# Unread products in three waits of TensorE at the end of a mixture-of-experts stage

## The chip, the cores and the metric

The kernel runs on one core of one Trainium2 chip. The metric is the device time of one execution, in microseconds. The median of three runs of the kernel before is 1942.1 us (1941.19 to 1943.78).

## The reference, cut to what matters

Two layers over 512 positions of width 1024, in float32. Each layer is a mixer (layer 0: dilated attention beside a convolution; layer 1: retention) and then a mixture of experts: 32 SwiGLU experts of hidden width 512, each position going to two of them.

```python
h = x
for layer in range(DEPTH):
    u = rms_norm(h, mix_norm[layer])
    h = h + mixer(u, ...)                  # even_mixer, then odd_mixer
    h = h + hierarchical_moe(rms_norm(h, ffn_norm[layer]), ...)
return rms_norm(h, final_norm)

# hierarchical_moe, for each block of rows that chose expert e:
hid = silu(xblk @ w_gate[e]) * (xblk @ w_up[e])
y = hid @ w_down[e]                        # then times the row's gate, summed by token
```

## The kernel before, in words

The positions lie in four tiles of 128 (q = 0 to 3). Each large product is made of three passes with operands split into a high and a low part (w_hi, w_lo, uT_hi, uT_lo); ScalarE (ACT) makes the high part of each 1 MB half of a weight block, VectorE (DVE) the low part. Each engine's order of work is written out by hand, and semaphores tie them. PSUM has 8 banks; `plan_banks` deals them out in a fixed order. `open_bank(name)` on PE waits until the readers of a bank's earlier use have given it back (`bank_free`), and the consumers wait for `bank_full`.

**The end of a mixture-of-experts stage.** The outputs of the first 30 experts go to DRAM by rows and come back as rows by token, and DVE adds them to h (L1845). The outputs of the last two experts stay on the chip. ACT and DVE split them (`keep_y`, ACT L1370 and DVE L1836), and PE brings them to their tokens by products with a 0/1 matrix: `last_rows(q, half, i)` (L964, L965), i being which of the two experts. PE first runs i = 0 for both halves of tile 0, then waits for the last expert's rows (`y_act` and `y_dve`), then runs the rest: for each tile q and each half, i = 0 (unless it is done) and i = 1. Tile q, half s, has bank 2q + s. That is 4 products ahead of the wait and 28 behind it.

**What DVE does with them.** In its order: for tile 0 the two adds of PSUM to h (L1935), for tile 1 the same; in layer 0 then the low part of half 0 of the next stage's weights (`split_lo`, L638), then `norm(2, 0)`, which writes the normed tile 0 to xs (L1524, L1527); for tile 2 two adds, `norm(2, 1)`, `copy_rows(2, 0)` (L1539, the low parts of tile 0's transposes; it waits for the transposes on PE and for ACT's high parts, L1208); for tile 3 two adds, `norm(2, 2)`, `copy_rows(2, 1)`. Each add of half s of tile q gives bank 2q + s back.

**What PE does next, in layer 0.** `norm_tile(2, q)` waits for the normed tile (`xs_ready`), and for each half of it opens a bank and makes four transposes with the identity into it (L785). By the bank plan the two halves of tile 0 have banks 4 and 5, those of tile 1 banks 6 and 7, of tile 2 banks 0 and 1, of tile 3 banks 2 and 3: so tile 0's transposes need banks that DVE's adds of tile 2 give back, and tile 1's need those of tile 3. The stage's first product block follows (`dense_half`, L776 to L778), with the transposes of the next tile ahead of each tile's group of 12 products: transposes 0, transposes 1, products 0, transposes 2, products 1, and so on. After layer 1 there is only the final norm, which PE has no part in.

`square` holds five 128x128 constant matrices in float32: `square[:, 0]` is the identity and `square[:, 1]` is all ones.

Of the kernel before, what the change touches and what calls it, by code (L numbers as in the profile page):

```python
# [28 lines left out]
P = 128  # L29
# [35 lines left out]
ARENA = 55168  # L65
EMPTY = 4096.0
BY_ROWS = EXPERTS - 2


def shape_constants():  # L70
# [186 lines left out]
def trunk_kernel(nc, x, even_w_in, even_w_out, odd_w_in, odd_w_out, expert_w_gate, expert_w_up, expert_w_down,  # L257
                 gains, conv_w, conv_p, router_w, router_b, c_square, c_tab_a, c_tab_r, c_slot, c_small, out):
    banks = plan_banks()
# [22 lines left out]
    with ExitStack() as ctx:  # L282
# [3 lines left out]
        psum = ctx.enter_context(nc.psum_tensor("psum", [P, 8, 512], F32))  # L286
# [6 lines left out]
        def place(name, shape, dt=F32, at=None):  # L293

            size = int(np.prod(shape[1:])) // (2 if dt == BF16 else 1)
            if at is None:
                at, top[0] = top[0], top[0] + (size + 7) // 8 * 8
            assert at + size <= ARENA, name
            return nc.alloc_sbuf_tensor_at(name, shape, dt, offset=base + 4 * at)[tuple([slice(None)] * len(shape))]
# [10 lines left out]
        square = place("square", [P, 5, P])  # L310
# [271 lines left out]
        def last_product(n):  # L582

            if n < moe_start[0]:
                kind, c = even_blocks[n]
                name = ("out0", c, 3) if kind == "w_out" else \
                    {"pair0": ("val", 1), "pair1": ("val", 3), 0: ("proj", "q", 3), 1: ("proj", "k", 3), 2: ("v", 3)}[c]
            else:
                kind, hd = odd_blocks[n - first_odd]
                name = {"qk": ("qk", hd, 3), "wo": ("out1", hd, 1, 3), "v": ("rv", hd, 3), "g": ("rg", hd, 3)}[kind]  # L590
            bank, _, full = banks.at(*name)
            return bank_full[bank], full
# [8 lines left out]
        def half_used(n, half):  # L601

            if half:
                return last_product(n)
            if n in half_count:
                return first_half, half_count[n]
            bank, _, full = banks.at("out1", odd_blocks[n - first_odd][1], 0, 3)
            return bank_full[bank], full
# [158 lines left out]
        def _(pe):  # L767
            def open_bank(*name):
                b, u, _ = banks.at(*name)
                if u:  # L770
                    pe.wait_ge(bank_free[b], u)
                return psum[:, b], bank_full[b]
# [4 lines left out]
                nc.tensor.matmul(dst, still[1], moving[0], start=False, stop=False)  # L777
                return nc.tensor.matmul(dst, still[0], moving[1], start=False, stop=stop)  # L778

            def norm_tile(n, q):  # L780
                pe.wait_ge(xs_ready, TILES * n + q + 1)
                for half in range(2):
                    dst, full = open_bank("norm", n, q, half)
                    for j in range(4):
                        mm = nc.tensor.transpose(dst[:, j * P:(j + 1) * P],  # L785
                                                 xs[:, q * DM + 4 * half + j:(q + 1) * DM:KC], ident)
                    mm.then_inc(full, 1)
# [21 lines left out]
            def dense_half(n, half, names, x_hi, x_lo, channels_out, norm=None, tiles=None, ends=True, chunks=None):  # L809

                pe.wait_ge(lo_ok[half], dense[n] + 1)
                hi, lo = parts(half)
                for i in tiles or range(len(names)):
                    name = names[i]
                    if half == 0:
                        dst, full = open_bank(*name)
                    else:  # L820
                        b, _, _ = banks.at(*name)
                        dst, full = psum[:, b], bank_full[b]
                    c = slice(i * P, (i + 1) * P)
                    for j in range(4):
                        if j == 0 and norm is not None:
                            if not channels_out:
                                copied(pe, "norm", norm, i, half)
                            elif i == 0:
                                for q in range(TILES):
                                    copied(pe, "norm", norm, q, half)  # L830
                        if chunks is not None and i == 0:
                            pe.wait_ge(chunks, j + 1)
                        w = (hi[:, j], lo[:, j])
                        x = (x_hi[:, 4 * half + j], x_lo[:, 4 * half + j])
                        if channels_out:
                            mm = product(dst, [a[:, c] for a in w], x, half + j == 0, half * j == 3)
                        else:
                            mm = product(dst, [a[:, c] for a in x], w, half + j == 0, half * j == 3)
                    if half:
                        mm.then_inc(full, 1)  # L840
                if not half and ends:
                    mm.then_inc(first_half, 1)
# [47 lines left out]
            def moe(layer):  # L890
# [3 lines left out]
                dst, full = open_bank("logits", layer)  # L894
# [5 lines left out]
                dst, full = open_bank("pos", layer)  # L900
                pe.wait_ge(chosen, layer + 1)
                pe.wait_ge(count_ok, layer + 1)
                for q in range(TILES):
                    for t in range(q + 1):
                        nc.tensor.matmul(dst[:, q * EXPERTS:(q + 1) * EXPERTS], before if t == q else ones, both[:, t],
                                         start=(t == 0), stop=(t == q))
                for t in range(TILES):
                    mm = nc.tensor.matmul(dst[:, TILES * EXPERTS:(TILES + 1) * EXPERTS], ones, both[:, t],
                                          start=(t == 0), stop=(t == TILES - 1))
                mm.then_inc(full, 1)  # L910
                dst, full = open_bank("table", layer)
                pe.wait_ge(placed, 2 * layer + 1)
                for k in range(TOPK * TILES):
                    mm = nc.tensor.matmul(dst[:, 0:EXPERTS], oh[:, k, 0:P], rows[:, k], start=(k == 0),
                                          stop=(k == TOPK * TILES - 1))
                mm.then_inc(full, 1)
                dst, full = open_bank("slot_gate", layer)
                pe.wait_ge(placed, 2 * layer + 2)
                for k in range(TOPK * TILES):
                    mm = nc.tensor.matmul(dst[:, 0:2], oh[:, k, 0:P].bitcast(F32), last_gates[:, k], start=(k == 0),  # L920
                                          stop=(k == TOPK * TILES - 1))
# [38 lines left out]
                def last_rows(q, half, i):  # L960
                    b, _, _ = banks.at("last", layer, q, half)
                    slots = to_token[i][0:FIRST, q * P:(q + 1) * P]
                    c = slice(half * 512, (half + 1) * 512)
                    nc.tensor.matmul(psum[:, b], slots, last_hi[i][0:FIRST, c], start=(i == 0), stop=False)  # L964
                    return nc.tensor.matmul(psum[:, b], slots, last_lo[i][0:FIRST, c], start=False, stop=(i == 1))  # L965
# [8 lines left out]
                with pe.If(most > FIRST):  # L974
                    m = over[layer]
                    pe.wait_ge(m.lists, 1)
                    for c in range(1, SLOT_TILES):
                        for k in range(TOPK * TILES):
                            mm = nc.tensor.matmul(psum[:, 7, c * EXPERTS:(c + 1) * EXPERTS],
                                                  oh[:, k, SLOT_AT[c]:SLOT_AT[c] + P], rows[:, k],  # L980
                                                  start=(k == 0), stop=(k == TOPK * TILES - 1))
                    mm.then_inc(m.table, 1)
                    for c in range(1, SLOT_TILES):
                        with pe.Fori(0, EXPERTS) as e:
                            n = e + (EXPERTS * (c - 1) + 1)
# [20 lines left out]
                pe.wait_ge(m.y_dve, past + EXPERTS)  # L1006
                last_rows(0, 0, 0)
                last_rows(0, 1, 0)
                pe.wait_ge(m.y_act, past + EXPERTS + 1)
                pe.wait_ge(m.y_dve, past + EXPERTS + 1)  # L1010
                for q in range(TILES):
                    for half in range(2):
                        if q:
                            last_rows(q, half, 0)
                        _, full = open_bank("last", layer, q, half)
# [55 lines left out]
            for n in range(len(units) + VALUE_LAG):  # L1071
                if AHEAD <= n < len(units):
                    scores(n)
                if n in (CONV_AT + 2, CONV_AT + 8):
                    dst, full = open_bank("cmean" if n == CONV_AT + 2 else "cvar")
# [3 lines left out]
                if 0 <= m < len(units):  # L1079
                    q, hd = units[m]  # L1080
                    dst, full = open_bank("PT", (q, hd))
# [5 lines left out]
                if m >= 0:  # L1087
                    q, hd = units[m]
                    if hd == 0:
                        o_dst, _ = open_bank("O", q)  # L1090
# [8 lines left out]
            n = block_no[("even", "w_out", 0)]  # L1099
# [14 lines left out]

            n = block_no[("odd", "v", 0)]
            names = [("rv", 0, q) for q in range(TILES)]
            norm_tile(2, 0)
            for q in range(TILES):
                if q < TILES - 1:
                    norm_tile(2, q + 1)  # L1120
                dense_half(n, 0, names, uT_hi, uT_lo, False, 2, tiles=(q,), ends=(q == TILES - 1))
            dense_half(n, 1, names, uT_hi, uT_lo, False, 2)

# [382 lines left out]
        def _(dve):  # L1506
# [221 lines left out]
            def route(layer):  # L1728
# [25 lines left out]
                for k in range(TOPK):  # L1754
# [21 lines left out]
                gates = gate.rearrange("p k q -> p (k q)")  # L1776
                V.tensor_tensor(last_gates, chosen_all.rearrange("p k q n -> p (k q) n")[:, :, BY_ROWS:],
                                gates.unsqueeze(2).broadcast_to([P, TOPK * TILES, 2]), ALU.mult).then_inc(placed, 1)
# [4 lines left out]
                dve.wait_ge(index_ok, layer + 1)  # L1783
                V.tensor_copy(slot_token, index[:, 0, BY_ROWS:, 0])
                V.tensor_reduce(in_last, chosen_all.rearrange("p k q n -> p (k q) n")[:, :, BY_ROWS:], AX.X, ALU.add)
                V.scalar_tensor_tensor(out=gate_late, in0=rank, scalar=float(FIRST), in1=gates, op0=ALU.is_ge, op1=ALU.mult)
# [282 lines left out]
        def _(pool):  # L2069
# [13 lines left out]
            def gather(m, e, b):  # L2083

                G.indirect_dma_start(x_e[0:FIRST, b], None, xs_dram,  # L2085
                                     bass.IndirectOffsetOnAxis(ap=index[0:FIRST, 0, e, 0:1], axis=0),
                                     bounds_check=SEQ - 1, oob_is_err=False).then_inc(m.gathered[b], 16)
# [25 lines left out]
            for layer in range(DEPTH):  # L2113
# [8 lines left out]
                def landed_y(e):  # L2122

                    pool.wait_ge(m.scattered[e % 2], 16 * ((BY_ROWS * layer + e) // 2 + 1))
                    pool.sem_inc(m.y_free, 1)
# [3 lines left out]
                for e in range(EXPERTS):  # L2129
                    if e < EXPERTS - 2:  # L2130
                        pool.wait_ge(m.xT_psum, past + e + 1)
                        gather(m, e + 2, e % 2)
                    if 0 < e <= BY_ROWS:
                        pool.wait_ge(m.y_act, past + e + 1)
# [50 lines left out]
```

## Time and profile before

| | us |
|---|---|
| median of three runs | 1942.1 |
| the profiled execution, its own time | 1944.06 |
| span of its trace, first to last instruction | 1942.3 |
| PE busy | 1856.5 (96%) |
| DVE busy | 1477.1 (76%) |
| ACT busy | 1091.1 (56%) |
| mean granted TensorE clock | 0.973 of full |

Times in the rows are from the start of the span. The first mixture-of-experts stage ends near 882 us and the second at the end of the span. A matmul row's duration reaches from its start to its modelled end and overlaps the next one's, so what one product costs in a dense stretch is the distance of two starts: at full clock a 128x512 one is listed with 0.39 us, and starts follow each other by 0.23. PEclk is the granted clock: 1.00 is 2.4 GHz, 0.50 is 1.2 GHz, and a figure between them is a mean over a stretch that has both. A row of busy time by stretch gives the stretch and its length, then the busy time and the number of records of PE, of its weight loads (PEld), of DVE, ACT and POOL, and last PEclk, the DMA share and GB/s. A full float32 product shows as two matmul records; a transpose, or a product of split parts, as one.

### The profile page before, as it was taken

Reading aid. Unit: us, or ns where it says so; the run is one execution under the profiler, and the core shown is the slowest. Engines: PE = TensorE matmul, PEld = TensorE weight load, DVE = VectorE, ACT = ScalarE, POOL = GpSimd, SP = SyncE. Lnnn points to the kernel's source line nnn. Section 1 sums busy time; section 2 is a strip of 40 time slices with the busy share of each in tenths; the row PEclk is TensorE's granted clock in tenths of the full one; section 3 lists DMA queues with packets and bytes.
Section 4 is the critical chain, followed back from the end, with each engine's and each line's share of the span. In section 5 each row is a group of like instructions: output and inputs, shape, how many; then the busy total and the mean of one; then the engine's idle time right before and its main releaser. Section 6 shows DMA issues by size and latency. Waiting matters only on the chain.

```text
span 1942.3 us, 22709 instructions
## 1 busy us (share of the span) xinstructions
PE 1856.5 (96%) x8559; PEld 1390.9 (72%) x8565; DVE 1477.1 (76%) x1387; ACT 1091.1 (56%) x1059; POOL 267.9 (14%) x136
## 2 busy tenths in 40 slices
PE   6999979999999999999999999996999999999997
PEld 5876766777777777767787777784777777777775
DVE  4899657898989889895443535365889889888988
ACT  4225535777777777754221212234677777777774
POOL 0030001212221221200000000000122222222210
PEclk8999889999999999998999999997999999999998
DMA  7421037999999999994222222214899999999995
GB/s 264 174 87 44 17 140 263 359 366 361 369 375 370 367 367 370 367 348 164 92 80 87 87 87 87 87 44 172 329 370 372 369 366 360 365 365 364 368 372 201
DMA packets 77389, 494.93 MB, mean 255 GB/s; under 512 B 14745, under 2 KB 27033, under 8 KB 52624
## 3 DMA queue, kind: packets, MB, share of 16 engines
q1 hardware_dynamic: 60368, 467.68, 63.6%
q0 software_dynamic: 13888, 16.26, 2.5%
q10 hardware_dynamic: 3072, 10.18, 1.4%
q8 instruction: 38, 0.62, 0.1%
q14 instruction: 23, 0.19, 0.0%
HBM read 492.53 MB, written 34.08 MB: 271 GB/s over the span
## 4 chain that ended last, share of the span: by engine, by line
PE 87%; DVE 6%; issue 2%; ACT 2%; DMA 2%; SPq 0%; ACTq 0%; DVEq 0%; POOLq 0%
PE psum L857 12%; PE psum L858 12%; PE psum L862 12%; PE psum L776 8%; PE psum L777 8%; PE psum L778 8%; PE psum L879 6%; PE psum L880 6%; PE psum L883 6%; PE psum L846 3%; PE psum L1166 2%; DVE xs L1572 2%; PE psum L871 1%; DVE w_lo L651 1%; PE psum L785 1%
## 5 line engine op out<-in xcount | busy, mean ns | idle before, releaser
L651 DVE TENSOR_TENSOR w_lo<-raw,w_hi 128x2048 fp32r<-128x2048 f32 x384 | 863.2, 2289 | 138.4 <-ACT w_hi L661 136.7
L661 ACT ACTIVATE w_hi<-raw 128x2048 fp32r<-128x2048 f32 x384 | 713.8, 1911 | 29.7 <-DMA raw<-in_expert_w_up 18.8
L857 PE MATMUL psum<-w_hi,uT_hi 128*96 128x512 f32 x1024 | 406.6, 397 | 8.3 <-DVE uT_lo L1812 8.3
L858 PE MATMUL psum<-w_hi,uT_lo 128*96 128x512 f32 x1024 | 403.8, 394 | 0.0
L632 ACT ACTIVATE w_hi<-raw 128x2048 fp32r<-128x2048 f32 x46 | 87.8, 1913 | 345.1 <-PE psum L778 342.9
L862 PE MATMUL psum<-w_lo,uT_hi 128*96 128x512 f32 x1024 | 278.4, 394 | 0.0
L638 DVE TENSOR_TENSOR w_lo<-raw,w_hi 128x2048 fp32r<-128x2048 f32 x46 | 105.3, 2290 | 211.8 <-ACT w_hi L632 208.1
L2091 POOL DMA_INDIRECT y_dram<-y_e,index x60 | 131.4, 2190 | 823.7 <-DVE y_e L1829 782.9
L857 PEld LDWEIGHTS psum<-w_hi,uT_hi 128*96 128x96 f32 x1024 | 168.5, 165 | 75.0 <-DVE uT_lo L1812 9.3
L862 PEld LDWEIGHTS psum<-w_lo,uT_hi 128*96 128x96 f32 x1024 | 166.2, 162 | 70.4
L2085 POOL DMA_INDIRECT x_e<-xs_dram,index x64 | 120.0, 1875 | 699.1 <-DVE index L1805 643.2
L858 PEld LDWEIGHTS psum<-w_hi,uT_lo 128*96 128x96 f32 x1024 | 166.7, 163 | 66.6
L879 PE MATMUL psum<-w_hi,uT_hi 128*96 128x512 f32 x512 | 205.5, 401 | 5.6 <-DVE uT_lo L1818 5.6
L880 PE MATMUL psum<-w_hi,uT_lo 128*96 128x512 f32 x512 | 202.1, 395 | 0.0
L776 PE MATMUL psum<-w_hi,uT_hi 128*128 128x512 f32 x352 | 139.7, 397 | 1.4 <-DVE h L1972 1.4
L883 PE MATMUL psum<-w_lo,uT_hi 128*96 128x512 f32 x512 | 138.5, 392 | 0.0
L777 PE MATMUL psum<-w_hi,uT_lo 128*128 128x512 f32 x352 | 138.0, 392 | 0.0
L778 PE MATMUL psum<-w_lo,uT_hi 128*128 128x512 f32 x352 | 137.9, 392 | 0.0
L1347 ACT ACTIVATE uT_hi<-psum 128x384 fp32r<-128x384 f32 x128 | 56.0, 490 | 139.2 <-PE psum L846 139.2
L879 PEld LDWEIGHTS psum<-w_hi,uT_hi 128*96 128x96 f32 x512 | 85.0, 166 | 37.0 <-DVE uT_lo L1818 5.9
L883 PEld LDWEIGHTS psum<-w_lo,uT_hi 128*96 128x96 f32 x512 | 82.9, 162 | 35.1
L776 PE MATMUL psum<-uT_hi,w_hi 128*128 128x512 f32 x256 | 102.2, 399 | 4.8 <-DVE w_lo L638 4.8
(212 smaller groups left out, 2270.2 us busy)
## 6 DMA issues: line engine op xcount, KB each, us to landing
raw<-in_expert_w_gate SPq DMA_DIRECT2D x64, 2048.0 KB, 9.9
raw<-in_expert_w_up SPq DMA_DIRECT2D x64, 2048.0 KB, 11.0
raw<-in_expert_w_down SPq DMA_DIRECT2D x64, 2048.0 KB, 10.0
raw<-in_odd_w_in SPq DMA_DIRECT2D x8, 2048.0 KB, 8.6
raw<-in_odd_w_in SPq DMA_DIRECT2D x8, 1024.0 KB, 8.2
raw<-in_odd_w_out SPq DMA_DIRECT2D x4, 2048.0 KB, 7.8
raw<-in_even_w_in SPq DMA_DIRECT2D x3, 2048.0 KB, 10.3
raw<-in_even_w_in SPq DMA_DIRECT2D x4, 1024.0 KB, 12.4
```

Source lines behind the costliest of these rows:

```text
L651: nc.vector.tensor_tensor(part(w_lo[b]), src, part(w_hi[b]).bitcast(F32), ALU.subtract).then_inc(m.lo[b], 1)
L661: nc.scalar.activation(part(w_hi[b]), src, ACT.Copy).then_inc(m.hi[b], 1)
L776: nc.tensor.matmul(dst, still[0], moving[0], start=start, stop=False)
L777: nc.tensor.matmul(dst, still[1], moving[0], start=False, stop=False)
L778: return nc.tensor.matmul(dst, still[0], moving[1], start=False, stop=stop)
L857: nc.tensor.matmul(psum[0:r, bank], xeT_hi[:, c, 0:r], hi[:, j], start=(half + j == 0), stop=False)
L858: nc.tensor.matmul(psum[0:r, bank], xeT_lo[:, c, 0:r], hi[:, j], start=False, stop=False)
L862: mm = nc.tensor.matmul(psum[0:r, bank], xeT_hi[:, c, 0:r], lo[:, j], start=False, stop=(half * j == 3))
L879: nc.tensor.matmul(psum[0:r, 5 + half], hidT_hi[:, j, 0:r], hi[:, j], start=(j == 0), stop=False)
L880: nc.tensor.matmul(psum[0:r, 5 + half], hidT_lo[:, j, 0:r], hi[:, j], start=False, stop=False)
L883: mm = nc.tensor.matmul(psum[0:r, 5 + half], hidT_hi[:, j, 0:r], lo[:, j], start=False, stop=(j == HC - 1))
L2091: G.indirect_dma_start(y_dram, bass.IndirectOffsetOnAxis(ap=index[0:FIRST, 0, e, 1:2], axis=0), y_e[0:FIRST, b], None, bounds_check=TOPK * ...
```

## The change

A helper `warm(dst, times)` issues `times` products of the ones by the identity, both 128x128 float32, into the first 128 columns of a PSUM bank. Nothing reads the result: the next products into that bank begin with start=True and overwrite it. It is called at three places: with 8 in `moe(layer)`, in both layers, between the first `last_rows` and the wait for the last expert's rows, into the bank of tile 1, half 0; with 12 at the head of `norm_tile(2, 0)`; and with 8 at the head of `norm_tile(2, 1)`. The bank in `norm_tile` comes from a call of `open_bank`, which is evaluated as the argument of `warm`, so every `norm_tile` now waits for its first bank ahead of its wait for `xs_ready`, also where it issues no products.

```diff
--- before.py
+++ after.py
@@ -65,6 +65,7 @@
 ARENA = 55168
 EMPTY = 4096.0
 BY_ROWS = EXPERTS - 2
+WARM = (8, 12, 8)
 
 
 def shape_constants():
@@ -777,7 +778,13 @@
                 nc.tensor.matmul(dst, still[1], moving[0], start=False, stop=False)
                 return nc.tensor.matmul(dst, still[0], moving[1], start=False, stop=stop)
 
-            def norm_tile(n, q):
+            def warm(dst, times):
+
+                for _ in range(times):
+                    nc.tensor.matmul(dst[:, 0:P], square[:, 1], square[:, 0], start=True, stop=True)
+
+            def norm_tile(n, q, fillers=0):
+                warm(open_bank("norm", n, q, 0)[0], fillers)
                 pe.wait_ge(xs_ready, TILES * n + q + 1)
                 for half in range(2):
                     dst, full = open_bank("norm", n, q, half)
@@ -1006,6 +1013,7 @@
                 pe.wait_ge(m.y_dve, past + EXPERTS)
                 last_rows(0, 0, 0)
                 last_rows(0, 1, 0)
+                warm(psum[:, banks.at("last", layer, 1, 0)[0]], WARM[0])
                 pe.wait_ge(m.y_act, past + EXPERTS + 1)
                 pe.wait_ge(m.y_dve, past + EXPERTS + 1)
                 for q in range(TILES):
@@ -1114,10 +1122,10 @@
 
             n = block_no[("odd", "v", 0)]
             names = [("rv", 0, q) for q in range(TILES)]
-            norm_tile(2, 0)
+            norm_tile(2, 0, WARM[1])
             for q in range(TILES):
                 if q < TILES - 1:
-                    norm_tile(2, q + 1)
+                    norm_tile(2, q + 1, 0 if q else WARM[2])
                 dense_half(n, 0, names, uT_hi, uT_lo, False, 2, tiles=(q,), ends=(q == TILES - 1))
             dense_half(n, 1, names, uT_hi, uT_lo, False, 2)
```

## Rows read from the trace of the kernel before

**Rows 1.** The page: busy time of the engines; the chain that ended last, by engine.

```profile
PE 1856.5 (96%) x8559; PEld 1390.9 (72%) x8565; DVE 1477.1 (76%) x1387; ACT 1091.1 (56%) x1059; POOL 267.9 (14%) x136
...
PE 87%; DVE 6%; issue 2%; ACT 2%; DMA 2%; SPq 0%; ACTq 0%; DVEq 0%; POOLq 0%
```

**Rows 2.** Busy time by stretch, TensorE's clock (PEclk, 1.00 is full), DMA share.

```profile
873.01:877.10 4.09, 4.09 (x11) 3.23 (x12) 3.28 (x4) 2.61 (x2) 0.00 (x0) 0.58 1.11 351
...
884.67:888.80 4.13, 1.95 (x8) 1.59 (x9) 3.93 (x7) 2.52 (x5) 0.00 (x0) 0.50 0.01 3
...
888.80:894.20 5.40, 5.38 (x17) 4.62 (x18) 4.57 (x7) 2.52 (x5) 0.00 (x0) 0.51 0.00 0
...
897.00:1303.00 406.00, 404.59 (x1732) 318.35 (x1731) 179.18 (x218) 99.60 (x100) 0.00 (x0) 1.00 0.25 88
...
1400.00:1900.00 500.00, 500.00 (x2359) 364.02 (x2357) 450.73 (x309) 373.76 (x309) 116.72 (x56) 1.00 0.96 367
```

**Rows 3.** Timeline, PE, end of the first MoE: start, duration, line, products, [idle before].

```profile
869.92 1.09 PE L883 MATMUL psum<-w_lo,uT_hi 128*96 128x512 f32 x4
...
873.01 0.47 PE L964 MATMUL psum<-last_y,uT_hi 96*128 96x512 f32 x1 [2.00 <-ACT last_y L1370]
...
873.89 0.63 PE L965 MATMUL psum<-uT_lo,uT_hi 96*128 96x512 f32 x1
...
874.32 0.63 PE L964 MATMUL psum<-last_y,uT_lo 96*128 96x512 f32 x1
...
881.72 0.39 PE L965 MATMUL psum<-uT_hi,uT_lo 96*128 96x512 f32 x1
```

**Rows 4.** Timeline, DVE, the same stretch.

```profile
872.41 1.40 DVE L1836 SCALAR_TENSOR_TENSOR uT_hi<-psum,rt,last_y 96x512 fp32r<-96x512 f32 x2 [0.73 <-ACT last_y L1370]
...
877.89 2.48 DVE L1935 TENSOR_TENSOR h<-h,psum 128x512 f32<-128x512 f32 x4 [1.56 <-issue]
...
880.29 2.28 DVE L638 TENSOR_TENSOR w_lo<-raw,w_hi 128x2048 fp32r<-128x2048 f32 x1
...
882.68 1.28 DVE L1527 SCALAR_TENSOR_TENSOR xs<-h,stat,gain_row 128x1024 f32<-128x1024 f32 x1
...
883.88 1.28 DVE L1935 TENSOR_TENSOR h<-h,psum 128x512 f32<-128x512 f32 x2
...
887.99 1.27 DVE L1935 TENSOR_TENSOR h<-h,psum 128x512 f32<-128x512 f32 x2
```

**Rows 5.** Timeline, PE, the first tiles of the next norm.

```profile
884.70 1.95 PE L785 MATMUL psum<-square,xs 128*128 128x128 f32 x8 [2.60 <-DVE h L1935]
...
888.82 1.94 PE L785 MATMUL psum<-square,xs 128*128 128x128 f32 x8 [2.17 <-DVE h L1935]
...
890.41 0.77 PE L776 MATMUL psum<-w_hi,uT_hi 128*128 128x512 f32 x1
...
894.97 1.04 PE L785 MATMUL psum<-square,xs 128*128 128x128 f32 x8
```

**Rows 6.** Timeline, end of the second MoE.

```profile
1922.07 0.39 PE L965 MATMUL psum<-uT_lo,uT_hi 96*128 96x512 f32 x1
...
1922.93 1.40 DVE L1836 SCALAR_TENSOR_TENSOR uT_hi<-psum,rt,last_y 96x512 fp32r<-96x512 f32 x2 [0.99 <-ACT last_y L1370]
...
1924.44 0.47 PE L964 MATMUL psum<-last_y,uT_lo 96*128 96x512 f32 x1 [1.98 <-issue]
...
1928.11 2.48 DVE L1935 TENSOR_TENSOR h<-h,psum 128x512 f32<-128x512 f32 x4 [1.25 <-issue]
...
1928.63 0.40 PE L965 MATMUL psum<-uT_hi,uT_lo 96*128 96x512 f32 x1
```

**Rows 7.** Timeline, PE: nearest rows to an added product.

```profile
948.54 4.48 PE L1156 MATMUL psum<-qkT 128*128 128x512 f32 x16
...
1308.56 1.16 PE L785 MATMUL psum<-square,xs 128*128 128x128 f32 x8 [0.82 <-DVE xs L1527]
...
1331.33 3.55 PE L920 MATMUL psum<-rt,oh 128*128 128x2 f32 x16
```

## The prediction

> **What bounds the kernel now.** I read the page first. PE is busy 96% of the span and 87% of the chain that ended last is PE, DVE 6% [rows 1]. Busy time by stretch says where: from 897 to 1303 us PE is busy 404.59 of 406 us, from 1400 to 1900 us all 500 [rows 2]. So PE sets the time there, and whatever moves the start of the stage at 890 us moves the end.
>
> Then the timelines of the two ends of a mixture-of-experts stage, where the new products stand, asking of each wait which release ended it.
>
> *Rows of the last expert, layer 0.* PE is idle for 2.0 us ahead of the first product of `last_rows`, at 873.01 [rows 3]. That idle time lies before the new products, so they can't fill it. The wait in front of which they stand (for DVE's `keep_y`, which runs 872.41 to 873.81 [rows 4]) costs nothing now: the fourth product starts at 873.89 and the fifth, behind the wait, at 874.32, which is the pace of half clock, 0.43 us a product [rows 3].
>
> *The same, layer 1.* Here the four products come early, the last at 1922.07, DVE ends at 1924.33 and PE goes on at 1924.44 [rows 6]: a real wait of 2.1 us (from 1922.30, one step of 0.23 behind the last start).
>
> *Norm of tiles 0 and 1, layer 0.* PE starts tile 0's transposes at 884.70 after 2.60 us idle, tile 1's at 888.82 after 2.17 us, and both are put down to DVE L1935, the adds that give banks back, not to L1527, which writes the normed tile [rows 5]. DVE's order shows the same: xs of tile 0 starts at 882.68 and the next instruction starts at 883.88; the first of the two adds behind it (1.28 us together, 0.64 each) ends at 884.52 and gives back bank 4, and PE starts. The adds of tile 3 start at 887.99, the first ends at 888.63 and gives back bank 6, and PE starts at 888.82 [rows 4, 5]. The bank wait ends last in both cases. The 12 and the 8 products go into just these banks, and `open_bank` is called before them: they can't start in the idle time. They start when it is over.
>
> **Price of one product.** The trace has none of 128x128 by 128x128 alone. The nearest is L1156: 16 records with 5120 columns together (two records a product, widths 512, 384, 256, 128) take 4.48 us at full clock, of which 0.17 is the last one's tail [rows 7]: 0.84 ns a column, 0.11 us a record of 128 columns, 0.22 us a product. From the side of the weight load, L920 moves 2 columns only and still takes 3.55/16 = 0.22 us a record at half clock, 0.11 at full [rows 7]. Both agree: 0.22 us a product at full clock, 0.43 at half. So 8 products are 1.8 or 3.4 us, 12 are 2.6 or 5.1 us.
>
> **Part 1, layer 0, 8 products.** They start at 874.32. The clock is at half until about 877 (mean 0.58 in 873.01 to 877.10 [rows 2]): 6.3 products until then, the rest at 0.22, done at 877.4. Behind them come 28 products at 0.23. DVE's four adds start at 877.89, 0.62 us each [rows 4]; the fourth starts at 879.75 and needs the 12th product, which now starts at 877.4 + 11 x 0.23 = 879.9 and ends 0.39 later: 0.6 us late. `split_lo` and xs of tile 0 stand behind it on DVE, so the 0.6 reaches the release of bank 4. The last of the 28 ends near 884.0 instead of 882.1, and isn't needed before 887.99. Ends: 0 (full clock, or a shorter 2.0 us stall) and 2.7 (half clock throughout). I take 0.6.
>
> **Part 2, layer 1, 8 products.** They start at 1922.30 into a gap of 2.1 us and take 1.8 at full clock: hidden. That they may keep the clock up buys nothing: DVE's adds start at 1928.11 after idle time that is put down to issue, not PE, and the 12th product ends at 1929.02 where the fourth add needs it at 1929.97 [rows 6]. If they ran at 3.4 us they would be 1.3 late against 0.95 of slack: 0.4. I take 0.
>
> **Part 3, 12 products ahead of tile 0's transposes.** Cost 2.6 to 5.1 us, all on the path. In the trace the clock is at half here, 0.50 from 884.67 to 888.80 [rows 2], after 2.6 us without work. With part 1 that gap shrinks to about 1.2 us (884.0 to 885.2); a gap of 0.82 at 1308 left the next eight transposes at full pace, 1.16 us [rows 7]. So they may start at full clock, or start at half and come up while they run. I take 3.7.
>
> **Part 4, from tile 0's transposes to the release of bank 6.** 888.82 - 884.70 = 4.12 us now [rows 5]. At full clock eight transposes take 1.04 instead of 1.95 [rows 5], but ACT and DVE in between keep their pace; I estimate 0 to 0.6 saved and take 0.5.
>
> **Part 5, 8 products ahead of tile 1's transposes.** 1.8 to 3.4 us, all on the path, behind an idle gap of some 2.6 us, as PE has nothing to do between. Both gaps of 2 us and more in layer 0 had half clock behind them (the pace of 0.43 from 873.89 [rows 3], the 0.50 from 884.67 [rows 2]). I take 2.9.
>
> **Part 6, what the clock gives back.** Tile 1's transposes reach the first large product in 1.59 us (888.82 to 890.41); at full clock up to 0.9 less, taken 0.4. Tile 0's 12 products with the first of tile 2's transposes behind them take 894.97 - 890.41 = 4.56 us at a mean clock of 0.51 [rows 2, 5]; at full clock 12 x 0.23 = 2.8: 1.8 less, 0.8 less if a few stay at half, taken 1.6. Behind 895 the clock is full now too.
>
> **Other edits.** Every `norm_tile` has one more wait, on a bank that it waited for anyway; the later of the two releases is the same. 16 of them, in stages where PE waits: 0, at most 0.11 each (one PE step), 1.8 in all.
>
> **Sum.** 0.6 + 0 + 3.7 - 0.5 + 2.9 - 0.4 - 1.6 = +4.7 us. On the profiled execution: 1944.06 + 4.7 = 1948.8, whose own time is 1942.3 of span and 1.8 around it. It was 2.0 above the median of the three runs, so against that: 1942.1 + 4.7 = 1946.8 us. All cheap: 0 + 2.6 - 0.6 + 1.8 - 0.9 - 1.8 = +1.1. All dear: 0.6 + 5.1 + 3.4 - 1.0 = +8.1.
>
> **A rule of the Trainium skill.** The stretch 884.67 to 888.80 holds only transposes on PE and stays at 0.50 [rows 2]. "TensorE: Matmul & The Clock Gate" (Part 4: PE-mode transpose) says that transposes don't count as work for the clock. By it the clock would be at half for all of part 5 and for the transposes behind it (3.4 for 2.9, nothing for the 0.4), and the sum would be +5.6, 1947.7 us. The row agrees but is no proof, since the engine was idle for half of that stretch.
>
> **Rivals.**
> *Clock stays up.* The new products hold full clock from 874 to 895: +1.1 to +2.5 us, 1943.2 to 1944.6. For it: dense work, one gap shortened. Against: a 2.6 us gap remains before part 5.
> *Half clock throughout.* +6.5 to +8.1, about 1949.5. For it: 0.50 and 0.51 over 9.5 us [rows 2].
> *Hidden after all, the other side.* If banks 4 and 6 were back at least 2.6 and 1.8 us before the normed tiles, the products would fill the waits and leave only the clock's gain: -0.6 - 0.9 - 1.8 = -3.3, 1938.8 us. It decides at the order of the two releases. Against it: both waits are put down to L1935 [rows 5], and on DVE xs stands ahead of the adds [rows 4].
> *Absorbed later.* In 1400 to 1900 the DMA share is 0.96 [rows 2]; were transfers the bound and running ahead, the loss would vanish: 1942.1. Against it: DMA share is 0.25 from 897 to 1303, so it isn't running ahead; weights wait for buffers that PE's stage frees.
>
> **How the numbers follow.** A difference of 0.2% is 3.9 us. My forecast (+2.5 to +6.5): 0.62, of which 0.15 lies under 3.9. Half clock throughout (and more): 0.13. Clock stays up: 0.13. Absorbed: 0.05. Hidden: 0.05, mostly above -3.9. Something else that moves with the code (the idle times put down to issue) 0.02. Slower by over 0.2%: 0.47 + 0.13 + 0.01 = 0.61; same 0.35; faster 0.04. The range from +1.2 to +8.1 is 1943.3 to 1950.2.
>
> **What would show it.** The new line has 36 products, 72 records. At about 885.2 its first record has the idle time of 2 to 3 us before it in layer 0's norm, released by DVE's adds, and L785 of tile 0 follows 2.6 to 5.1 us later without idle time; the same for tile 1. The transposes of tile 2 start near 899.7 for 894.97. In layer 1 the gap at 1922 is filled and DVE's adds follow DVE's own work at the same distance as now. The forecast is wrong if the new products start before the adds, if tile 2's transposes start before 896, or if the span from there to the end is shorter than before.

## The result, and the profile after

In 22 runs each, the changed kernel has a median of 1945.16 us and the kernel before 1942.6 us. The ratio is 1.0014, with a 95% interval of 1.0008 to 1.0021: 2.7 us slower (1.6 to 4.1). It is slower beyond the noise, but by less than 0.2%. The scatter grew too: runs lie at 1941.0 to 1945.0 us before and at 1941.9 to 1949.7 after. (A few runs near 1980 us and above, of both these kernels and of most of those below, are left out of every comparison; the only profiles of 0, 0, 0 and of the first "all inside waits" are of such runs, so the table below has no distance for them.)

The profiled execution of the changed kernel took 1942.4 us, with a span of 1940.6, 1.7 less than the profiled one of before. So the two spans can't be compared as they stand. First the page, PE's busy time and the chain by engine:

```profile
PE 1858.1 (96%) x8637; PEld 1393.4 (72%) x8637; DVE 1477.1 (76%) x1387; ACT 1090.6 (56%) x1059; POOL 264.1 (14%) x136
...
PE 89%; DVE 6%; issue 2%; ACT 2%; DMA 1%; ACTq 0%; DVEq 0%; POOLq 0%
```

PE has 78 records more than in [rows 1] and 1.6 us more busy time. 78 isn't 72, the 36 products with two records each: some matmul records can be missing from a trace.

The timeline of PE at the end of the first mixture-of-experts stage, which answers to [rows 3] and [rows 5] (L890 is L883 of before, L971 and L972 are L964 and L965, L792 is L785, L784 is the new line):

```profile
867.49 1.08 PE L890 MATMUL psum<-w_lo,uT_hi 128*96 128x512 f32 x4
...
871.36 3.56 PE L784 MATMUL psum<-square 128*128 128x128 f32 x16
...
874.63 0.53 PE L971 MATMUL psum<-last_y,uT_lo 96*128 96x512 f32 x1
...
880.90 0.39 PE L972 MATMUL psum<-uT_hi,uT_lo 96*128 96x512 f32 x1
...
882.64 2.94 PE L784 MATMUL psum<-square 128*128 128x128 f32 x24 [1.35 <-DVE h L1943]
...
885.42 1.04 PE L792 MATMUL psum<-square,xs 128*128 128x128 f32 x8
...
888.69 2.05 PE L784 MATMUL psum<-square 128*128 128x128 f32 x16 [2.23 <-DVE h L1943]
...
890.58 1.04 PE L792 MATMUL psum<-square,xs 128*128 128x128 f32 x8
...
891.38 0.48 PE L777 MATMUL psum<-w_hi,uT_hi 128*128 128x512 f32 x1
...
894.22 1.04 PE L792 MATMUL psum<-square,xs 128*128 128x128 f32 x8
```

The new products start at 882.64, at the end of an idle time that DVE's adds end, and tile 0's transposes follow them without idle time; the same at 888.69 for tile 1. DVE in that stretch, which answers to [rows 4]:

```profile
875.44 2.04 DVE L1943 TENSOR_TENSOR h<-h,psum 128x512 f32<-128x512 f32 x3 [1.55 <-PE psum L972]
...
877.70 0.69 DVE L1943 TENSOR_TENSOR h<-h,psum 128x512 f32<-128x512 f32 x1 [0.22 <-PE psum L972]
...
880.70 1.28 DVE L1535 SCALAR_TENSOR_TENSOR xs<-h,stat,gain_row 128x1024 f32<-128x1024 f32 x1
...
881.90 1.27 DVE L1943 TENSOR_TENSOR h<-h,psum 128x512 f32<-128x512 f32 x2
...
887.96 1.27 DVE L1943 TENSOR_TENSOR h<-h,psum 128x512 f32<-128x512 f32 x2
```

xs of tile 0 starts at 880.70, the adds behind it at 881.90, and PE wakes at 882.64, 0.74 us behind their start. The fourth add of the first group is set apart now: it starts at 877.70 and waited 0.22 us for PE.

Since everything ahead of the stage moved too, I measure from the start of the last group of four low-part products of the last expert: 869.92 before [rows 3], 867.49 after. Each column is the distance from there.

| event in layer 0 | before | after |
|---|---|---|
| DVE's fourth add | 9.83 | 10.21 |
| PE starts behind the release of bank 4 | 14.78 | 15.15 |
| tile 0's transposes | 14.78 | 17.93 |
| PE starts behind the release of bank 6 | 18.90 | 21.20 |
| tile 1's transposes | 18.90 | 23.09 |
| first large product | 20.49 | 23.89 |
| tile 2's transposes | 25.05 | 26.73 |

So 1.7 us are lost here in the profiled execution. They aren't absorbed in the next stage; the first product behind the long gap of layer 1's routing is, in the timeline of PE before and then after:

```profile
1326.29 0.43 PE L905 MATMUL psum<-both,count_w 128*128 128x32 bf16 x10 [9.39 <-issue]
```

```profile
1325.48 0.43 PE L912 MATMUL psum<-both,count_w 128*128 128x32 bf16 x10 [9.38 <-issue]
```

From the last group it is 456.37 us before and 457.99 after, +1.6. What made the span shorter has nothing to do with the new products: the last group came 2.4 us sooner (867.49 for 869.92, where no product had been added yet; in the first 30 us of the span the granted clock is 1.00 where it was 0.78 before), and the part behind 1325.48 took 0.9 less (615.1 for 616.0), all but 0.1 of it ahead of layer 1's last group.

The clock, from busy time by stretch (the columns of [rows 2]), is at full from the first of the 12 on, where it was 0.50 and 0.51 before:

```profile
882.64:894.20 11.56, 9.33 (x68) 8.66 (x69) 7.49 (x13) 4.83 (x10) 0.00 (x0) 1.00 0.02 8
```

And the end of the second stage, DVE and PE, which answers to [rows 6]:

```profile
1920.79 1.95 PE L784 MATMUL psum<-square 128*128 128x128 f32 x16
...
1921.29 1.41 DVE L1844 SCALAR_TENSOR_TENSOR uT_hi<-psum,rt,last_y 96x512 fp32r<-96x512 f32 x2 [0.84 <-ACT last_y L1378]
...
1922.79 0.47 PE L971 MATMUL psum<-last_y,uT_lo 96*128 96x512 f32 x1
...
1926.44 2.48 DVE L1943 TENSOR_TENSOR h<-h,psum 128x512 f32<-128x512 f32 x4 [1.24 <-issue]
```

The 8 products fill the gap from 1920.79 and end at 1922.74, together with DVE's 1922.70, and PE goes on at 1922.79. DVE's adds start 3.74 us behind the end of its own work, as before (1928.11 - 1924.33 = 3.78), after idle time put down to issue. From the start of layer 1's last group to the end of the span it is 21.80 us (1918.80 to 1940.6), before 21.86 (1920.44 to 1942.3). No gain, no loss.

### The profile page after: what moved, and what is told of

Read it like the earlier page. It is cut to its first block, busy times and chain, and to the rows that moved or that the text cites. A ratio compares the mean times of both kernels' runs of the same rounds, so it can differ in the third digit from the quotient of the medians.

```text
span 1940.6 us, 22861 instructions
## 1 busy us (share of the span) xinstructions
PE 1858.1 (96%) x8637; PEld 1393.4 (72%) x8637; DVE 1477.1 (76%) x1387; ACT 1090.6 (56%) x1059; POOL 264.1 (14%) x136
## 4 chain that ended last, share of the span: by engine, by line
PE 89%; DVE 6%; issue 2%; ACT 2%; DMA 1%; ACTq 0%; DVEq 0%; POOLq 0%
PE psum L864 12%; PE psum L865 12%; PE psum L869 12%; PE psum L777 8%; PE psum L778 8%; PE psum L779 8%; PE psum L886 6%; PE psum L887 6%; PE psum L890 6%; PE psum L853 3%; PE psum L1174 2%; DVE xs L1580 2%; PE psum L878 1%; DVE w_lo L652 1%; DVE w_lo L639 1%
## 5 line engine op out<-in xcount | busy, mean ns | idle before, releaser
L890 PE MATMUL psum<-w_lo,uT_hi 128*96 128x512 f32 x512 | 138.1, 391 | 0.0
L890 PEld LDWEIGHTS psum<-w_lo,uT_hi 128*96 128x96 f32 x512 | 82.6, 161 | 35.0
```

The lines of the kernel that those rows point to most:

```text
L890: mm = nc.tensor.matmul(psum[0:r, 5 + half], hidT_hi[:, j, 0:r], lo[:, j], start=False, stop=(j == HC - 1))
```

## The experiments

Theory A: the 12 and the 8 products start only when the banks are given back, and their time is on the path, less what the clock gives back. Theory B: the loss comes from somewhere else, first of all from the 8 in layer 0 that delay the last rows. In the table, the time against the kernel before is the ratio less one, times 1942.6 us. The distance is that of tile 2's transposes from the last group of the low part, in one profile each.

| kernel | ratio (95% interval) | us | distance |
|---|---|---|---|
| before | | | 25.05 |
| changed: 8, 12, 8 | 1.0014 (1.0008 to 1.0021) | +2.7 | 26.73 |
| changed, again | 1.0015 (1.0004 to 1.0026) | +2.9 | 26.96 |
| 8, 0, 0 | 0.9998 (0.9988 to 1.0007) | -0.4 | 25.17 |
| 0, 12, 0 | 1.0014 (1.0005 to 1.0024) | +2.7 | 26.72 |
| 0, 0, 8 | 1.0005 (0.9996 to 1.0015) | +1.0 | 26.94 |
| 0, 0, 0 (order of the waits alone) | 1.0001 (0.9992 to 1.0011) | +0.2 | |
| 0, 12, 8 | 1.0019 (1.0010 to 1.0028) | +3.7 | 27.90 |
| 0, 24, 8 | 1.0038 (1.0024 to 1.0051) | +7.4 | 32.69 |
| 0, 12, 8 inside the waits | 0.9989 (0.9980 to 0.9998) | -2.1 | 22.39 |
| 0, 12, 11 inside the waits | 0.9987 (0.9977 to 0.9996) | -2.5 | 22.40 |
| 11 in the down wait alone | 0.9990 (0.9981 to 0.9999) | -1.9 | 26.45 |
| all inside waits | 0.9973 (0.9963 to 0.9983) | -5.2 | |
| all inside waits, again | 0.9981 (0.9972 to 0.9991) | -3.7 | 23.31 |

### One part at a time

```diff
-WARM = (8, 12, 8)
+WARM = (8, 0, 0)
```

> WARM = (8, 0, 0): only the products ahead of the last expert's rows stay, in both layers; every norm_tile keeps its early bank wait. Theory A (the 12 and the 8 in the norm start only when DVE's adds give banks 4 and 6 back, so all their time is on the path, less what the clock gives back): with those gone the loss goes. DVE's fourth add is 0.4 to 0.6 us late, tile 0's transposes may come at full clock after a shorter gap (up to 0.8 less): -1.5 to +0.6 us against the kernel before. Theory B (the loss comes from the 8 in layer 0, which delay 28 products behind them): +2 to +3 us stays. In the profile: L784 with 32 records, L792 of tile 0 about 15.1 us behind the last group of L890 of layer 0 (14.8 before).

Measured -0.4 us (-2.3 to +1.4). PE in its profile:

```profile
882.71 1.22 PE L792 MATMUL psum<-square,xs 128*128 128x128 f32 x8 [1.44 <-DVE h L1943]
...
886.49 1.94 PE L792 MATMUL psum<-square,xs 128*128 128x128 f32 x8 [2.56 <-DVE h L1943]
```

Bank 4 comes back 15.23 us behind the last group, as with the full change; the gap ahead of tile 0's transposes is 1.44 us instead of 2.60, and they run at full clock (1.22 us for eight). But behind the next gap the clock is at half again (1.94) and nothing is won. Theory B falls: its +2 to +3 lies outside the interval.

```diff
-WARM = (8, 12, 8)
+WARM = (0, 12, 0)
```

> WARM = (0, 12, 0): only the 12 ahead of tile 0's transposes. Theory A: they start where the transposes started before, 14.8 us behind the last group of L890, and take 2.6 us at full clock to 5.1 at half; the gap ahead of them is again 2.6 us, so I expect half clock at first and about 4. The clock gives 0.5 to 2 back later: +1.5 to +4.5 us. Theory B: 0 within 1 us.

Measured +2.7 us (1.0 to 4.7). PE in its profile:

```profile
884.25 5.02 PE L784 MATMUL psum<-square 128*128 128x128 f32 x24 [4.09 <-DVE h L1943]
...
889.11 1.04 PE L792 MATMUL psum<-square,xs 128*128 128x128 f32 x8
```

The 12 start 14.68 us behind the last group, where the transposes started before, behind an idle time ended by DVE's add. Here they ran mostly at half clock, behind a gap of 4.09 us where the changed kernel had 1.35: 5.02 us for the 2.94 of the changed kernel. All of it is on the path; the distance is 1.7 us more than before, since transposes and products behind ran at full clock.

```diff
-WARM = (8, 12, 8)
+WARM = (0, 0, 8)
```

> WARM = (0, 0, 8): only the 8 ahead of tile 1's transposes. Theory A: they start at DVE's add of tile 3 and take 1.8 to 3.4 us, and give back up to 0.8 (transposes) and 1.8 (products of tile 0): -0.5 to +2 us. Theory B: 0 within 1 us.

Measured +1.0 us (-0.8 to +2.9), which no change can't be told from. PE in its profile:

```profile
887.88 3.79 PE L784 MATMUL psum<-square 128*128 128x128 f32 x16 [2.08 <-DVE h L1943]
...
891.46 1.92 PE L792 MATMUL psum<-square,xs 128*128 128x128 f32 x8
```

16 records take 3.79 us and the transposes behind them 1.92: half clock. The distance is 26.94, 1.9 more than before.

```diff
-WARM = (8, 12, 8)
+WARM = (0, 0, 0)
```

> WARM = (0, 0, 0): no products, only the bank wait ahead of the xs_ready wait in every norm_tile. Theory A: both waits had to pass before; 0 within 0.5 us, and in the profile the same distances as before (tile 0's transposes about 14.8 us and tile 2's about 25 us behind the last group of L890). Rival: the order of the waits or the moved code costs part of the 2.7 us: +1 or more.

Measured +0.2 us (-1.6 to +2.1). The order of the waits is not where the loss is.

```diff
-WARM = (8, 12, 8)
+WARM = (0, 12, 8)
```

> WARM = (0, 12, 8): the changed kernel without the products ahead of the last expert's rows. Theory A: these shorten the gap ahead of tile 0 from 2.6 to 1.3 us and so helped the 12 to run at full clock; without them the 12 start at half clock and cost up to 2.5 us more, less the 0.4 to 0.6 us by which DVE's fourth add was late: +3 to +5.5 us against the kernel before (+2.7 with them). Rival: they only cost, and without them the loss is smaller, +1.5 to +2.3.

Measured +3.7 us (1.9 to 5.4). PE in its profile:

```profile
879.01 0.63 PE L971 MATMUL psum<-last_y,uT_lo 96*128 96x512 f32 x1
...
883.59 2.94 PE L784 MATMUL psum<-square 128*128 128x128 f32 x24 [0.89 <-DVE h L1943]
...
889.65 3.68 PE L784 MATMUL psum<-square 128*128 128x128 f32 x16 [2.23 <-DVE h L1943]
```

The time lies in the expected range (+3 to +5.5), but not for the expected reason: the 12 ran at full clock (2.94 us) here, and the 8 did not (3.68). Nor was the gap ahead of the 12 the expected 2.6 us. In this execution the last expert's rows ran at half clock until 879.4, so they ended late and left 0.89 us idle; in "0, 12, 0" they ran at full clock, left 4.09 us, and the 12 behind it were dear. That the 8 in the rows' wait help by keeping the clock up isn't settled: in the three profiles that have them the gap is 1.19 to 1.44 us with full clock behind it, but +3.7 without them and +2.7 with them have overlapping intervals.

### More products in the same place

```diff
-WARM = (8, 12, 8)
+WARM = (0, 24, 8)
```

> WARM = (0, 24, 8): the products ahead of tile 0's transposes doubled, none in the rows' wait. Theory A: each of the further 12 stands on the path, and by then the clock is up: +2.6 us more than the changed kernel, +4.5 to +7 in all, and the profile has some 48 records of L784 in one piece of 6 to 8 us. Rival (the products' time is hidden and the loss comes from elsewhere): no more than the changed kernel, +2.7.

Measured +7.4 us (4.7 to 9.9), in five runs, just above the expected +4.5 to +7; against 0, 12, 8 that is 3.7 more for 12 products, between 2.6 and 5.1, the price at full and at half clock (the two intervals overlap a little; the distance grows by 4.8). PE in its profile:

```profile
883.62 7.73 PE L784 MATMUL psum<-square 128*128 128x128 f32 x48 [4.09 <-DVE h L1943]
...
891.18 1.04 PE L792 MATMUL psum<-square,xs 128*128 128x128 f32 x8
```

48 records in one piece, and the transposes start 7.56 us behind them. At full clock all along it would be 5.5, but behind 4.09 us idle the granted clock was 0.50 until 888.0 and came up only then, while they ran. The rival, that their time is hidden, falls.

### The same products inside the waits

```diff
     def norm_tile(n, q, fillers=0):
-        warm(open_bank("norm", n, q, 0)[0], fillers)
+        if fillers:
+            warm(open_bank("norm", n, 2, 0)[0], fillers)
         pe.wait_ge(xs_ready, TILES * n + q + 1)
```

With WARM = (0, 12, 8). The products go into bank 0, where tile 2's transposes will go: DVE has given it back after the first of its adds, long before PE ends the last rows.

> WARM = (0, 12, 8), but the products go into bank 0, which DVE gave back about 3.5 us before PE ends the last rows, instead of into the bank that the transposes need; the waits for xs_ready and for the bank stand behind them. So they run inside the two gaps of 2.6 and 2.2 us. Theory A: nothing is left on the path but 0 to 0.2 us (12 products are 2.64 us), and the clock's gain stays: -1.5 to -3.3 us against the kernel before if the clock stays up, and transposes of tile 0 about 14.8 us behind the last group of L890. A rival, that products in the gaps don't keep the clock up: 0 or up to +2.5 us, as at half clock they overrun the gaps. A rival, that something in the code's layout costs the time: as slow as the changed kernel, +2.7.

Measured -2.1 us (-3.9 to -0.4). PE in its profile:

```profile
880.67 2.84 PE L784 MATMUL psum<-square 128*128 128x128 f32 x24
...
883.34 1.12 PE L793 MATMUL psum<-square,xs 128*128 128x128 f32 x8
...
884.30 1.95 PE L784 MATMUL psum<-square 128*128 128x128 f32 x16
...
887.03 1.22 PE L793 MATMUL psum<-square,xs 128*128 128x128 f32 x8 [0.78 <-DVE h L1944]
```

The same 12 and 8 products as in the kernel with 0, 12, 8, which is 3.7 us slower than before; they write another bank, and the wait for the transposes' own bank stands behind them instead of ahead (the order of the waits alone had measured +0.2 us). The 12 run from 880.67, and tile 0's transposes start 14.87 us behind the last group (14.78 before). Everything behind them runs at full clock, and a gap of 0.78 is left ahead of tile 1. Tile 2's transposes come at 22.39, 2.7 us sooner than before. This pair settles the cause: behind the bank wait the products are on the path, ahead of it they are not.

```diff
-WARM = (0, 12, 8)
+WARM = (0, 12, 11)
```

> As the kernel with the products in the waits, but 11 instead of 8 in the wait ahead of tile 1's transposes, where a gap of 0.8 us was left: 11 x 0.22 = 2.4 us for a gap of 2.7. Theory A: the same as with 8, within 0.5 us (-2 us against the kernel before), as the clock had stayed up at tile 1 with 8 already; where the clock is at half, 11 overrun the gap by up to 2 us. So no better than -2.1.

Measured -2.5 us (-4.5 to -0.8), distance 22.40: no difference to 8 that can be told.

### The wait ahead of the last down product

In the kernel before PE waits 2.8 us for the last expert's transposed hidden rows, too, in both layers.

```diff
                 transpose_hidden(m)
+                warm(psum[:, 2], 11)
                 down(EXPERTS - 1, n_moe - 1, 0)
```

> WARM = (0, 0, 0) and 11 products in each layer in the wait ahead of the last expert's down product. Theory A: -1.5 to -3.5 us. Rival (DVE and ACT set the time there): 0.

(WARM = (0, 0, 0) otherwise.) Measured -1.9 us (-3.7 to -0.2). PE in its profile, layer 1:

```profile
1909.10 2.65 PE L784 MATMUL psum<-square 128*128 128x128 f32 x22
...
1912.07 0.47 PE L886 MATMUL psum<-w_hi,uT_hi 128*96 128x512 f32 x1 [0.33 <-DVE uT_lo L1827]
...
1912.38 0.39 PE L887 MATMUL psum<-w_hi,uT_lo 128*96 128x512 f32 x1
...
1912.61 0.39 PE L886 MATMUL psum<-w_hi,uT_hi 128*96 128x512 f32 x1
```

The gap ahead of the down product shrinks to 0.33 us, and its steps are 0.23 us from the second start on. The kernel before, the same place in layer 0, ACT's next weights there, and layer 1:

```profile
863.94 0.74 PE L879 MATMUL psum<-w_hi,uT_hi 128*96 128x512 f32 x1 [2.81 <-DVE uT_lo L1818]
...
874.49 3.71 ACT L632 ACTIVATE w_hi<-raw 128x2048 fp32r<-128x2048 f32 x2 [2.18 <-DMA raw<-in_odd_w_in]
...
1914.20 0.47 PE L879 MATMUL psum<-w_hi,uT_hi 128*96 128x512 f32 x1 [2.81 <-DVE uT_lo L1818]
...
1914.76 0.63 PE L879 MATMUL psum<-w_hi,uT_hi 128*96 128x512 f32 x1
```

In layer 1 its steps are at half clock (0.63 us listed), and from the down product's start to the end of the span it was 1942.3 - 1914.20 = 28.1 us; now it is 1939.2 - 1912.07 = 27.1, 1.0 less. The same place in layer 0 with the 11 products, all engines:

```profile
861.54 0.47 PE L886 MATMUL psum<-w_hi,uT_hi 128*96 128x512 f32 x1 [0.32 <-DVE uT_lo L1827]
...
873.52 3.72 ACT L633 ACTIVATE w_hi<-raw 128x2048 fp32r<-128x2048 f32 x2 [4.91 <-DMA raw<-in_odd_w_in]
...
880.15 0.17 DVE L1533 RECIPROCAL stat<-stat 128x1 f32<-128x1 f32 x1 [0.68 <-ACT stat L1236]
...
880.35 1.29 DVE L1536 SCALAR_TENSOR_TENSOR xs<-h,stat,gain_row 128x1024 f32<-128x1024 f32 x1
```

xs of tile 0 starts 880.35 - 861.54 = 18.81 us behind the down product's start; before it was 882.68 - 863.94 = 18.74. In layer 0 the gain is gone: ACT starts its part of the next weights when their transfer has landed, 11.98 us behind the down product's start for 10.55 before (874.49 - 863.94), and DVE waits 0.68 us for a sum that ACT makes behind them. (The distance from the last group, 26.45, is longer only because that group comes 4.68 us behind the down product's start here, where it was 5.98; to tile 2's transposes it is 31.13 us from the down product's start, before 31.03.) So half of the rival holds: in layer 0 PE doesn't set the time here, in layer 1 it does. This pair of profiles accounts for about 1 of the 1.9 us; the rest lies within the interval and isn't explained.

```diff
-WARM = (0, 0, 0)
+WARM = (0, 12, 11)   # into bank 0, as above; with the 11 in the down wait
```

> The kernel with 12 and 11 products in the waits, none in the rows' wait, and 11 more in each layer in the wait of 2.8 us ahead of the last expert's down product (for its transposed hidden rows), into bank 2, whose readers are done. Theory A (a product in a real wait is free and keeps the clock up for what follows): the down product, of which 8 to 13 steps run at 0.43 instead of 0.23 us, is 1.5 to 2.5 us shorter in each layer; in layer 1 all of it reaches the end, in layer 0 up to 1.4: -3.5 to -6 us against the kernel before, 1.5 to 3.5 better than with 12 and 11 alone. Rival (DVE and ACT, not PE, set when the last rows are ready): no better than -2.5.

Measured -5.2 us (-7.2 to -3.3), median 1938.13 for 1943.54. And once more:

> The kernel with all its products in real waits (12 and 11 in the norm, 11 ahead of each last down product) once more, for an undisturbed profile and a second interval: -4 to -6 us again. In the profile, with the product groups of the last down product and of tile 0 all at 0.23 us a step: no half clock between 858 and 890 us of layer 0, except perhaps behind the idle time of about 2 us ahead of the last rows, which nothing fills; tile 2's transposes 22.4 us behind the last group of L890.

Measured -3.7 us (-5.4 to -1.7): somewhat under what was expected, with overlapping intervals. It is faster than the kernel before and the changed kernel both times; against 12 and 11 alone (-2.5, -4.5 to -0.8) the intervals overlap. PE in its profile:

```profile
878.90 2.84 PE L784 MATMUL psum<-square 128*128 128x128 f32 x24
...
881.94 1.22 PE L793 MATMUL psum<-square,xs 128*128 128x128 f32 x8 [0.19 <-DVE h L1945]
...
882.99 2.62 PE L784 MATMUL psum<-square 128*128 128x128 f32 x22
...
885.72 1.22 PE L793 MATMUL psum<-square,xs 128*128 128x128 f32 x8
```

Both groups end with the wait (idle 0.19 us, and none), and the transposes run at full clock. As expected, the only half clock between 857 and 897 us is behind the idle time ahead of the last rows (0.66 from 871 to 876, 1.00 in the stretches around it). The distance is 23.31 and not 22.4 as expected: with the down product at full clock the last group comes early and DVE doesn't, so the mark from which I count has moved. From the down product's start to tile 2's transposes it is 27.99 us, for 31.03 before.

## Why the prediction was right or wrong

The place and the sign were right: the new products start when the adds give the banks back, their time is on the path, nothing absorbs it later, and layer 1's are hidden and buy nothing. The rival "hidden after all" fell for the changed kernel, and the kernel that makes it true by another bank gave -2.1, where the rival's price was -3.3. "Absorbed later" fell by the distances at 1326 us, and by 24 products.

The sizes were off, all in one direction: +4.7 forecast (+2.5 to +6.5), +2.7 measured (1.6 to 4.1), at the lower edge, and +1.7 in the profiled stage. The sum's terms beside the profile after:

| term | forecast | profile after |
|---|---|---|
| part 1, release of bank 4 later | +0.6 | +0.4 |
| part 3, 12 products | +3.7 | +2.8 (885.42 - 882.64) |
| part 4, transposes to bank 6 | -0.5 | -0.9 (3.27 for 4.12) |
| part 5, 8 products | +2.9 | +1.9 (890.58 - 888.69) |
| part 6, transposes to products | -0.4 | -0.8 (0.80 for 1.59) |
| part 6, tile 0's products | -1.6 | -1.7 (2.84 for 4.56) |

The price of a product was right at both clocks: 0.23 us at full (2.78 us for 12), and 3.58 us for 8 at half clock (887.88 to 891.46 in "0, 0, 8") for the 3.4 of the prediction. What failed is the clock that parts 3 and 5 stood on. I set part 5 near half, because the two gaps of 2 us and more in [rows 2, 3] had half clock behind them. In both profiles of the changed kernel a gap of 2.23 us ahead of the 8 had full clock behind it:

```profile
885.57 2.94 PE L784 MATMUL psum<-square 128*128 128x128 f32 x24 [1.19 <-DVE h L1943]
...
891.62 2.05 PE L784 MATMUL psum<-square 128*128 128x128 f32 x16 [2.23 <-DVE h L1943]
```

That is the second profile of the changed kernel, for which this was on record:

> The changed kernel once more, for a second profile and on the same chip as its parts: +2.7 us (1.6 to 4.1). In its profile the 12 and the 8 may run at another clock than in the first one, where both ran at full: the distance from the last group of L890 to tile 2's transposes was 26.7 us there and would be up to 31 with half clock, 25.0 in the kernel before.

It measured +2.9 us (0.8 to 5.1), at a distance of 26.96. So these two executions went by the rival "clock stays up" (+1.1 to +2.5), which had a chance of 0.13. The other kernels show both cases: the 12 at half in "0, 12, 0", the 8 at half in "0, 0, 8", "0, 12, 8" and "0, 24, 8". The median over runs, between that rival and my forecast, and the wider scatter would fit a mixture of the two, but that is argued, not shown: both profiled executions of the changed kernel have the 12 and the 8 at full clock, and none of those at 1948 us and more was profiled. Part of the scatter comes from elsewhere. The two executions are 4.4 us apart (spans of 1940.6 and 1945.0) and differ in this stage by 0.2 only; 2.7 us arise ahead of the last group (867.49 and 870.20), and 1.3 in layer 1's last down product, which has its last group 7.42 us behind its start in the second one and 6.10 (1912.70 to 1918.80) in the first:

```profile
1915.81 0.74 PE L886 MATMUL psum<-w_hi,uT_hi 128*96 128x512 f32 x1 [3.03 <-DVE uT_lo L1826]
...
1923.23 1.09 PE L890 MATMUL psum<-w_lo,uT_hi 128*96 128x512 f32 x4
```

So the 1 us between the +1.7 and +1.9 of the two profiles and the +2.7 and +2.9 of the medians isn't placed.

The case to which I had given the most, slower by over 0.2% (0.61), did not come: 2.7 us is 0.14%, the case to which I had given 0.35. The rule of "TensorE: Matmul & The Clock Gate" (Trainium skill, Part 4: PE-mode transpose), that transposes don't count for the clock, gave +5.6. Of that size nothing was measured, and the clock stayed at full here across tile 0's eight transposes and the gap behind them; the runs don't test the rule itself.

## What to carry to other kernels

Products that are to fill a wait have to be issued ahead of every semaphore wait that ends with it, and need a destination that is free by then; the same 12 and 8 products cost 3.7 us in the bank that was waited for and gained 2.1 in one that was free. Look for the release that ends the idle time (here the adds that give a bank back, not the normed tile), and for calls that hide a wait in an argument. Where the clock behind a gap enters a sum, carry both levels, and don't take one profile's level for the usual one.

## What the runs showed of the hardware that I had not expected

A gap of nearly the same length is followed by either clock: behind 2.23 us idle the 8 products took 2.05 us in the changed kernel and 3.68 and 3.42 in the kernels with 0, 12, 8 and 0, 24, 8. The 2.0 us of idle time ahead of the last rows in layer 0 was 1.74 to 2.16 us in nine profiles and under 0.8 in three (0, 12, 0; 0, 24, 8; 0, 12, 11 inside the waits); those three have 0.97 to 1.37 us more ahead of the last expert's rows, put down to issue, where DVE's `keep_y` ends just then (873.46 in 0, 12, 0, and PE goes on at 873.56). What PE waits for ahead of the first rows stays open; with 0, 12, 0 and 0, 24, 8 bank 4 came back at the distance of the kernel before all the same (14.68 and 14.69 for 14.78).
